# Attention over keys sorted into four residue classes, in plain float32 on row and column tiles of the array

### What does this kernel compute?

```python
DIL_PATTERNS = ((128, 1), (512, 4), (2048, 16))     # window, dilation
# 12 heads of 64. For each pattern, query t attends keys t, t-dil, ..., t-window:
s = q @ k.T * HEAD_DIM ** -0.5 - slope * (t_q - t_k)
o, lse = softmax(s) @ v, logsumexp(s)
mix = sum over patterns of softmax(lse over patterns) * o
h = x @ a_w_in                                       # q, k, v (768 columns each), memory queries
mo = softmax(qm @ mk.T * HEAD_DIM ** -0.5) @ mv      # 4 memory heads
x = layer_norm(ALPHA * x + concat(mix, mo) @ w_out)
x = layer_norm(ALPHA * x + (silu(x @ w_gate) * (x @ w_up)) @ w_down)
```

### Which lines change?

The keys beyond the last 256 positions are sorted by residue mod 4 (`key_order`), and the own rows too (`TURNED_ROWS`), through the whole kernel; the output is sorted back. Each class of 32 queries meets 256 far keys of its own class and the last 256, so 512 instead of 1024, and the bias table halves. S, T and A take a pair of heads: scores are matmuls of a 64 x 32 tile of queries against 256 columns of keys, values are matmuls of 128 x 32 tiles of the transposed probabilities against 64 columns. Queries, keys, values and probabilities are kept as float32 in one piece, with no high and low part. The division by the softmax sum moves from the probabilities to the output rows, and one transpose (R) takes the fold's place. The value projection of the last eight heads goes in one pass of 512 columns instead of two of 256. Rooms change: split pairs 4 to 6, raw tiles 4, 4, 6, 4 to 5, 4, 6, 2. The place of the steps and of the splits among them is set anew. The core of the diff (S, T, A and the splits of K, Q and V replace the functions shown above; their removed lines are left out):

```diff
-    units += [("k", 0), ("k", 1)] + [("v", 1, i) for i in range(2)] + [("k", 2), ("k", 3)]
-    units += [("v", 2, i) for i in range(2)] + [("k", 4), ("k", 5)]
+    units += [("k", 0), ("k", 1)] + [("v", 1, i) for i in range(4)] + [("k", p) for p in range(2, NPAIR)]
...
+    s += [("v", 1, 0), ("T", "m0", 0), ("T", "m0", 1), ("v", 1, 1), ("A", "m0", 0), ("A", "m0", 1), ("S", 1)]
+    s += [("v", 1, 2), ("R", "m0"), ("T", 0, 0), ("T", 0, 1), ("v", 1, 3), ("A", 0, 0), ("A", 0, 1)]
+    s += [("v", 1, 4), ("R", 0), ("T", 1, 0), ("T", 1, 1), ("v", 1, 5), ("A", 1, 0), ("A", 1, 1)]
+    s += [("v", 1, 6), ("R", 1), ("v", 1, 7)]
+    s += [("k", 2, 0), ("k", 2, 1), ("k", 3, 0), ("S", 2), ("k", 3, 1), ("T", 2, 0), ("T", 2, 1), ("S", 3)]
+    s += [("k", 4, 0), ("A", 2, 0), ("A", 2, 1), ("T", 3, 0), ("T", 3, 1), ("k", 4, 1), ("R", 2), ("A", 3, 0), ("A", 3, 1), ("S", 4)]
+    s += [("k", 5, 0), ("R", 3), ("T", 4, 0), ("T", 4, 1), ("k", 5, 1), ("A", 4, 0), ("A", 4, 1), ("S", 5), ("R", 4)]
+    s += [("wo", 0, 6), ("wo", 0, 7), ("T", 5, 0), ("T", 5, 1), ("wo", 0, 0), ("wo", 0, 1), ("A", 5, 0), ("A", 5, 1), ("wo", 0, 2),
+          ("R", 5), ("wo", 0, 3), ("wo", 0, 4), ("wo", 0, 5)]
...
-RAW0, RAW_K, RAW_X, RAW_V = 4, 4, 6, 4
-PAIR0, PAIR_B, PAIR_X = 4, 2, 2
+RAW0, RAW_K, RAW_X, RAW_V = 5, 4, 6, 2
+PAIR0, PAIR_B, PAIR_X = 6, 2, 2
...
+CLASSES = 4
+SIDE = P // CLASSES
+FIRST_FAR = (0, 1, 3, 4)
+TURNED_ROWS = np.arange(P).reshape(SIDE, CLASSES).T.reshape(-1)
+def key_order():
+    far = [np.arange(c, S - 2 * P, CLASSES) for c in range(CLASSES)]
+    rest = [np.concatenate([far[c][P:], far[c + 1][P:]]) for c in (0, 2)]
+    near = [np.arange(S - 2 * P, S - P), S - P + TURNED_ROWS]
+    return np.concatenate([far[0][:P], rest[0], far[1][:P], far[2][:P], rest[1], far[3][:P]] + near)
+def key_tiles(c):
+    return (FIRST_FAR[c], FIRST_FAR[c] + 1, NCORES - 2, NCORES - 1)
...
-    K = [[at(f"K{i}{h}", [P, S], F32R, R_K + (8 * i + 4 * h) * KB) for h in range(2)] for i in range(2)]
+    K = [at(f"K{i}", [P, NCORES, P], F32, R_K + 4 * i * KB) for i in range(4)]
...
-    PT = at("PT", [P, KT, 2 * P], F32R, R_PT)
+    PT = [at(f"PT{i}", [P, 4, P], F32, R_PT + 2 * KB * i) for i in range(4)]
...
+                per, n = (2, 512) if g[:2] == ("v", 1) else (4, M)
...
+                mm = three(group_bank(g, n), xh, xl, *part(u, k % per * n, n), *end)
...
+        if g[0] == "mv":
+            dst, src = mV[:, g[2], :], group_bank(g, M)
+        elif g[1] == 0:
+            dst, src = V[:, 0, g[2], :], group_bank(g, M)
+        else:
+            dst, src = V[:, 1:3, g[2], :], group_bank(g).rearrange("p (j d) -> p j d", d=M)
+        nc.scalar.activation(dst, src, ACT.Copy).then_inc(sem("value_out"), 1)
...
+        if g[0] == "mk":
+            ins = nc.vector.tensor_copy(mK[:, g[2], :], group_bank(g, M))
+        elif g[0] == "k":
+            if g == ("k", 0, 0):
+                dve.wait_ge(sem("unit_low"), LAST_EARLY + 1)
+            if g[1] >= 4:
+                dve.wait_ge(sem("scores"), TEAM_AT[g[1] - 4] + 1)
+            ins = nc.vector.tensor_copy(K[g[1] % 4][:, 4 * g[2]:4 * g[2] + 4, :], group_bank(g).rearrange("p (c t) -> p c t", t=P))
...
+    def S_pe(pe, q):
+        i = TEAM_AT[q]
+        L = int(q == "m1")
+        pe.wait_ge(sem("q_low_tiles"), L + 1)
+        if i == 0:
+            pe.wait_ge(sem("q_high_tiles"), 1)
         if i and not L:
+            pe.wait_ge(*logits(TEAMS[i - 1], 1))
+        if is_mem(q):
             pe.wait_ge(*group_out(("mk", L, 1)))
+            for t in range(2):
+                for hd in range(2):
+                    mm = nc.tensor.matmul(bank(score_bank(q) + hd, M, t * M), Q[own[hd], NPAIR + t, :], mK[own[hd], t, :], start=True, stop=True)
         else:
+            pe.wait_ge(*group_out(("k", q, 1)))
+            for far in (False, True):
+                for c in range(CLASSES):
+                    keys = FIRST_FAR[c] if far else NCORES - 2
+                    for hd in range(2):
+                        b = score_bank(q) + hd
+                        mm = nc.tensor.matmul(ps[sides[c], 512 * b + (0 if far else M):512 * b + (M if far else 2 * M)], Q[own[hd], q, sides[c]],
+                                              K[q % 4][own[hd], keys:keys + 2, :], start=True, stop=True)
         mm.then_inc(sem("scores"), 1)
...
+    def T_pe(pe, q, s):
+        i = TEAM_AT[q]
+        pe.wait_ge(*probs(q, s))
         if i:
+            pe.wait_ge(sem(f"turned_out{s}"), i)
+        for t in range(4):
+            mm = nc.tensor.transpose(bank(turn_bank(q) + s, P, t * P), Pr[buffer(q, s)][:, t * P:t * P + P], ident[:, :])
+        mm.then_inc(sem("turned"), 1)
+    def turned_probs(q, s):
+        return bank(turn_bank(q) + s).rearrange("p (t q) -> p t q", q=P)
+    def T_act(act, q, s):
+        i = TEAM_AT[q]
+        if s == 0:
+            act.wait_ge(sem("turned"), 2 * i + 1)
+            if i >= 2:
+                act.wait_ge(sem("weighted"), 2 * i - 3)
+            nc.scalar.activation(PT[buffer(q, 0)][:, :, :], turned_probs(q, 0), ACT.Copy).then_inc(sem("turned_out0"), 1)
+    def T_dve(dve, q, s):
+        i = TEAM_AT[q]
+        if s == 1:
+            dve.wait_ge(sem("turned"), 2 * i + 2)
+            if i >= 2:
+                dve.wait_ge(sem("weighted"), 2 * i - 2)
+            nc.vector.tensor_copy(PT[buffer(q, 1)][:, :, :], turned_probs(q, 1)).then_inc(sem("turned_out1"), 1)
+            dve.wait_ge(*probs(q, 1))
+            cs = slice(columns(q, 0)[0], columns(q, 1)[-1] + 1)
+            nc.vector.reciprocal(rden[:, cs], den[:, cs]).then_inc(sem("inverse"), 1)
+    def A_pe(pe, q, s):
+        i = TEAM_AT[q]
+        pe.wait_ge(sem(f"turned_out{s}"), i + 1)
+        if s == 0 and i >= 2:
+            pe.wait_ge(sem("mix_low"), i - 1)
+        out = 512 * out_bank(q)
+        if is_mem(q):
+            L = int(q == "m1")
             pe.wait_ge(*group_out(("mv", L, 1)))
             if L:
+                pe.wait_ge(sem("gelu"), 1)
+            for m in range(2):
+                h = 2 * m + s
                 for t in range(2):
+                    for cs in sides:
+                        mm = nc.tensor.matmul(ps[cs, out + HD * h:out + HD * h + HD], PT[buffer(q, s)][:, 2 * m + t, cs],
+                                              mV[:, t, HD * h:HD * h + HD], start=t == 0, stop=t == 1)
         else:
+            h = 2 * q + s
+            pe.wait_ge(*group_out(("v", min(h // 4, 1), KT - 1)))
+            for t in range(4):
+                for c, cs in enumerate(sides):
+                    mm = nc.tensor.matmul(ps[cs, out + HD * s:out + HD * s + HD], PT[buffer(q, s)][:, t, cs],
+                                          V[:, h // 4, key_tiles(c)[t], h % 4 * HD:h % 4 * HD + HD], start=t == 0, stop=t == 3)
         mm.then_inc(sem("weighted"), 1)
...
+    def A_dve(dve, q, s):
+        i = TEAM_AT[q]
+        if s == 0:
+            return
+        dve.wait_ge(sem("weighted"), 2 * i + 2)
+        dve.wait_ge(sem("inverse"), i + 1)
+        if i >= 2:
+            dve.wait_ge(sem("rows_turned"), i - 1)
+        if is_mem(q):
+            for m in range(2):
+                src = bank(out_bank(q), P, m * P).rearrange("p (h d) -> p h d", d=HD)
+                dst = rows[i % 2][:, m * P:m * P + P].rearrange("p (h d) -> p h d", d=HD)
+                inverse = rden[:, columns(q, 0)[0] + m:columns(q, 0)[0] + m + 3:2]
+                ins = nc.vector.tensor_tensor(dst, src, inverse.unsqueeze(2).to_broadcast([P, 2, HD]), ALU.mult)
+        else:
+            src = bank(out_bank(q), P).rearrange("p (h d) -> p h d", d=HD)
+            dst = rows[i % 2][:, 0:P].rearrange("p (h d) -> p h d", d=HD)
+            ins = nc.vector.tensor_tensor(dst, src, rden[:, columns(q, 0)[0]:columns(q, 1)[-1] + 1].unsqueeze(2).to_broadcast([P, 2, HD]), ALU.mult)
+        ins.then_inc(sem("head_rows"), 1)
     def mix_tiles(q):
         return slice(NPAIR, KT) if is_mem(q) else slice(q, q + 1)
     def mix_bank(q):
         n = 2 if is_mem(q) else 1
+        return bank(out_bank(q), n * P, M).rearrange("p (t q) -> p t q", q=P)
+    def R_pe(pe, q):
+        i = TEAM_AT[q]
+        pe.wait_ge(sem("head_rows"), i + 1)
         for t in range(2 if is_mem(q) else 1):
+            mm = nc.tensor.transpose(mix_bank(q)[:, t, :], rows[i % 2][:, t * P:t * P + P], ident[:, :])
+        mm.then_inc(sem("rows_turned"), 1)
...
-        keys = np.concatenate([np.zeros((S - P * (c + 1), D), x.dtype), x[0:P * (c + 1)]], 0)
+        keys = np.concatenate([np.zeros((S - P * (c + 1), D), x.dtype), x[0:P * (c + 1)]], 0)[key_order()]
```

More of the change, by code:

```diff
@@ L143, in units_of @@
         last = 1 if kind == "mv" else KT - 1
-        return [UNIT_OF[kind, step[1], i] for i in range(2)] if step[2] == last else []
+        return [UNIT_OF[kind, step[1], i] for i in range(4 if step[:2] == ("v", 1) else 2)] if step[2] == last else []
     if kind == "q":
@@ L172 @@
 FIRST_LATE = UNIT_OF["d", 0, 12]
[L173 to L176, removed]
```

(134 more changed lines are left out.)

256 lines of the change are left out of this document (57 added, 199 removed), and 40 rows, old and new, of tables (HIGHS_AT, LOWS_AT).

### Where does the old version spend its time?

How to read it: one execution, slowest core, us unless ns; L and a number is a source line. 1 busy time by engine, 2 the same in 40 slices (tenths; PEclk the granted TensorE clock), 3 DMA queues, 4 the chain that set the end, 5 groups by cost and what they waited for, 6 DMA issues and landing times.

```text
span 495.3 us, 6787 instructions; the slowest of 8 cores (493.1 to 495.3 us)
## 1 busy us (share of the span) xinstructions
PE 468.2 (95%) x2546; PEld 399.1 (81%) x2546; DVE 381.3 (77%) x507; ACT 310.3 (63%) x423; POOL 19.7 (4%) x16
## 2 busy tenths in 40 slices
PE   7999999999999999887999999998987999999993
PEld 4899889999899998676788888887865688888882
DVE  5686655663466436779899898999998879998985
ACT  4765365443344325656877877758874688878871
POOL 0000000000000000200000200110013000030000
PEclk9999999999999999988999999999998999999998
DMA  8998321232113242699999999999999999999201
GB/s 243 328 334 297 124 96 48 74 133 81 44 54 118 86 169 86 220 314 338 344 312 323 343 344 307 339 341 326 324 337 339 321 332 334 345 315 337 71 0 42
DMA packets 32020, 114.75 MB, mean 232 GB/s; under 512 B 3690, under 2 KB 4074, under 8 KB 31988
## 3 DMA queue, kind: packets, MB, share of 16 engines
q1 hardware_dynamic: 29672, 107.77, 65.6%
q10 hardware_dynamic: 2316, 6.55, 4.3%
HBM read 113.78 MB, written 0.52 MB: 231 GB/s over the span
## 4 chain that ended last, share of the span: by engine, by line
PE 83%; DVE 10%; DMA 3%; ACT 2%; issue 2%; SPq 1%; ACTq 0%; DVEq 0%
PE ps L492 24%; PE ps L494 24%; PE ps L493 24%; DVE low L474 5%; DMA raw<-xT 3%; PE ps L762 2%; PE ps L813 2%; PE ps L499 1%; PE ps L1058 1%; PE ps L702 1%; PE ps L701 1%; PE ps L852 1%; DVE PT L782 1%; SPq L449 1%; PE ps L1147 1%
## 5 line engine op out<-in xcount | busy, mean ns | idle before, releaser
L474 DVE TENSOR_TENSOR low<-raw,high 128x1024 fp32r<-128x1024 f32 x190 | 228.7, 1255 | 12.5 <-ACT high L469 11.8
L469 ACT ACTIVATE high<-raw 128x1024 fp32r<-128x1024 f32 x190 | 194.6, 1059 | 32.2 <-PE ps L494 29.3
L492 PE MATMUL ps<-high,rTh 128*128 128x512 f32 (+1 forms) x208 | 81.7, 393 | 3.1 <-DVE rTl L986 2.3
L494 PE MATMUL ps<-high,rTl 128*128 128x512 f32 (+1 forms) x208 | 80.3, 386 | 0.0
L493 PE MATMUL ps<-low,rTh 128*128 128x512 f32 (+1 forms) x208 | 80.2, 386 | 0.0
L492 PE MATMUL ps<-high,xTh 128*128 128x256 f32 (+1 forms) x208 | 61.4, 295 | 2.2 <-DVE low L474 1.1
L493 PE MATMUL ps<-low,xTh 128*128 128x256 f32 (+1 forms) x208 | 60.5, 291 | 0.0
L494 PE MATMUL ps<-high,xTl 128*128 128x256 f32 (+1 forms) x208 | 60.5, 291 | 0.0
L492 PEld LDWEIGHTS ps<-high,rTh 128*128 128x128 f32 x208 | 39.1, 188 | 11.6 <-DVE rTl L986 3.0
L494 PEld LDWEIGHTS ps<-high,rTl 128*128 128x128 f32 x208 | 39.1, 188 | 8.1
L493 PEld LDWEIGHTS ps<-low,rTh 128*128 128x128 f32 x208 | 39.1, 188 | 7.4
(11 more groups left out here) (129 smaller groups left out, 709.7 us busy)
## 6 DMA issues: line engine op xcount, KB each, us to landing
raw<-w SPq DMA_DIRECT2D x190, 512.0 KB, 14.8
B<-bias ACTq DMA_DIRECT2D x12, 512.0 KB, 3.5
raw<-xT SPq DMA_DIRECT2D x8, 512.0 KB, 11.5
raw<-memT SPq DMA_DIRECT2D x4, 512.0 KB, 9.5
wsT<-wsT SPq DMA_DIRECT2D x1, 768.0 KB, 11.6
X<-x SPq DMA_DIRECT2D x1, 512.0 KB, 3.5
out<-X SPq DMA_DIRECT2D x2, 256.0 KB, 2.0
folds<-folds ACTq DMA_DIRECT2D x1, 96.0 KB, 8.0
```

What stands on the lines that cost most here:

```text
L469: nc.scalar.activation(high, raws[RAW_SLOT[u]][:, :], ACT.Copy).then_inc(sem("unit_high"), 1)
L474: nc.vector.tensor_tensor(low, raws[RAW_SLOT[u]][:, :], high.bitcast(F32), ALU.subtract).then_inc(sem("unit_low"), 1)
L492: nc.tensor.matmul(dst, xh, wh, start=first, stop=False)
L494: return nc.tensor.matmul(dst, xl, wh, start=False, stop=last)
```

### How fast was the old version?

| | |
|---|---|
| time, median of 3 runs | 500.45 us (498.77 to 508.45) |
| the profiled execution: its time, its span | 497.13 us, 495.3 us |
| PE, PEld | 468.2 us (95%), 399.1 us (81%) |
| DVE, ACT | 381.3 us (77%), 310.3 us (63%) |
| DMA | 114.75 MB, mean 232 GB/s |
| spans of the 8 cores | 493.1 to 495.3 us |

### What did the forecast say?

TensorE was taken to bound attention, the DMA engines the stage from 215 us. Pairs of heads 14 us, wider value projection 2 and waits 1 gave about 17 us off 500.45: 483 us, 8 times in 10 between 470 and 499.

### Faster or slower?

Run time went down by 4.9%.

The kernel after took 480.12 us (median of 6 runs, 473.52 to 487.28), the kernel before 499.61 us beside it. No run took 480 us: in three of the six all cores kept a mean clock of 0.98 to 0.99 and it took 474 us, in the other three two or four cores were at 0.94 and it took 486 to 487. The ratio of the runs without such cores, 474.3 against 498.4 us, is 0.951, interval 0.947 to 0.954. That is not all of it. In two of three later series, which ran on three chips, the same kernel was run again and took 506.59 us against 498.69 (ratio 1.014, 1.009 to 1.019) and 505.86 against 497.62. The difference lies in TensorE's granted clock, so it has to be told beside the time: about 0.98 of full speed over the run in the first case, 0.89 in the others.

The account below looks back on a forecast made before the run.

Parts of the forecast that it names:

- The pair of heads: Attention stage, TensorE: a pair falls from 6.4 to 4.1 us, so the stage saves 14 us.
- imperfect packing: Attention scores and values: 48 small matmuls with own weight loads won't pack perfectly, so 2.9 us a pair together.
- 16 matmuls of 256 columns one after another: Rival in attention: tiles run serially, a pair's scores take 5.7 us, about 518 us in all; slower by over 2%: 0.12.
- The 2 us of the wider value projection: Value projections: 512 columns at 0.227 us each instead of twice 256 at 0.119 save 2 us.
- The waits of the last heads: Scores' wait on VectorE, 2.6 us: perhaps half of it, 1 us, is saved.
- Their saved splits are worth little there: Attention stage, about 60 to 215 us: VectorE and ScalarE work about half the time, so saving their splits brings little.
- the last stage would start and end earlier by as much: Stage from 215 us, DMA engines at 0.99 and more: same weights moved, so it shifts earlier by what TensorE saves.

### Why was the prediction right on the gain, and what it left out?

The forecast was 483 us, 17 us less, 8 times in 10 between 470 and 499, with 0.70 on a gain of over 2%. The median was 480.1 us, but that it lies so near is luck: three runs took 474 us and three 486 to 487, with part of the cores at a lower clock, and none took 480. At the clock that the forecast took for granted the gain was 24 us (474.3 against 498.4), and 21 to 27 us on each of the six cores that kept it in the profiled execution. By the medians of the cores it came from the start (1.3 us), the attention stretch (13.3) and the stretch from there to the gate matmuls of the SwiGLU network (11.5), less 1.4 us at the end. And when the unchanged kernel was run again in two later series, it took 506.6 and 505.9 us against 498.7 and 497.6, outside the forecast's range, as said below.

**The main cause is the halving of the keys.** Attention's matmuls ran on the engine that sets the end there, and there are now half as many scores, transposes and values. When the kernel before was given half the keys, with nothing else changed, its attention stretch fell from 139.3 to 126.4 us, and the whole by 14 us (485.0 against 499.1). The changed kernel has 126.0 us. The tiles are what lets each class of queries have its own keys; by themselves they save nothing, as a pair of heads takes 3.2 us in plain float32 on tiles and 3.1 in fp32r on the whole array for as many keys. So 14 of the 24 us are shown to be the halving. The other 10 lie between the first output matmul and the first gate matmul (35.5 us with half the keys alone, 25.8 in the changed kernel).

**The pair of heads was mis-sized twice.** The forecast put it at 6.4 us before and 4.1 after, saving 14 us in six pairs. From start to start it was 5.8 and 3.2 us, 3.4 with the edges, saving 14 to 16 us; that the two errors cancel in part is luck. Before, the transposes were taken from a row's busy time, 1.04 us a head; the timeline has 0.79, the rest being the last one's tail, in which the next matmul already runs. After, scores and values were put at 2.9 us, 1.5 of it for imperfect packing, and took 2.05. That the tiles pack was shown for the values: with the matmuls of one tile in a row the pair's values took 2.34 us instead of 1.03, and the attention stretch 6.8 us more. For the scores two in a row on one tile changed little (1.09 us instead of 1.02), but 16 matmuls of 256 columns one after another would take 5.7 us at the 1.4 ns a column of the fold before, and they took 1.02. The Trainium skill, page "TensorEngine Tiling (Array Packing)", section "Key Properties", says that different tiles can load weights and multiply in parallel; the trace agrees, in plain float32 too.

**The 2 us of the wider value projection were right**: put back to 256 columns, the stretch grew by 2.3 us.

**The waits of the last heads were the term most undersized.** The forecast gave them 1 us. Between the first output matmul and the first gate matmul the kernel before took 37.3 us and after 25.8. Some 5 of these 11.5 us are attention's own matmuls, of which the kernel before leaves 7 us for that stretch and the changed one 2 (estimates from the paces of a pair); they belong to the pairs. But 6.1 us on core 7 were waits of TensorE for VectorE's work on the last heads: the minimum of the scores, the turned probabilities, the keys and the sums. In the changed kernel none of them is left on that core, and 1.2 us at most on any; in exchange the wait for the norm's rows grew from 1.0 to 3.3 us there, so some 4 us are gained where 1 was forecast. Halving the keys alone did not take them away: it left 35.5 us, with 8.5 of such waits. What did is open. With the last pair's scores moved two matmul groups later and its transposes one, only 0.4 us came back, so that part of the order isn't the reason. The shorter chains per pair (no scaling, no high and low copies), the pairing and the rest of the order remain, and weren't tried apart.

**"Their saved splits are worth little there", said of VectorE and ScalarE, was too strong.** With each copy of keys and values made four times and of turned probabilities twice, which brings back about as much of their work as the change took away, the attention stretch grew by 6.7 us, 6.1 of it waits of a pair's scores. So the length of a chain ahead of a matmul counts there even where the engine has room.

**The step that fails in general is that the last stage would start and end earlier by as much.** It holds at equal clock: the last stretch, from the first gate matmul on, took 254.1 us before and 255.5 after. But in the later series it took 288 us, since the granted clock went to 0.81, between the two levels of 1.2 and 2.4 GHz, on all but a few cores 7 to 14 us after the gate matmuls began, and stayed there for most of the rest. That eats the 24 us and 8 more: 506.6 us, ratio 1.014. The kernel before, run in the same series, kept 0.98 on all cores in 19 of 21 executions. In one execution two cores of the changed kernel were spared and took 469 and 474 us beside 500 and more on the other six; the kernel before took some 494 on each core, so the work itself is 20 to 25 us shorter. The Trainium skill, page "TensorE: Matmul & The Clock Gate", Part 1, tells of a peak-current limiter that holds a die at 13/16 of the clock, 0.8125. The level agrees with the 0.81 of the traces; the extent does not always: in one execution of the first series the four cores of a die were held together, but in others two cores alone, and once cores 4 and 5 were spared with 6 and 7 of their die held. Here the measurement decides.

What in the change brings this level on is open. It isn't the restart of the gate matmuls at 1.2 GHz alone: with TensorE kept busy ahead of them, six to eight cores had 0.81 all the same (503.9 us), two of them, in the profiled execution, from 38 us on. It isn't that TensorE had no pause: with 7.6 us of pause ahead of the output projection 0.81 followed (516.8 us). The kernel before with half the keys kept 0.98 (485.0 us) with an attention stretch as short and as dense, so that alone isn't it. Whether it is the float32 tiles, or the order of loads and splits, wasn't tried; nor is it known why the first series was largely spared, where in three of six executions only two or four cores had the lower mean clock, in the profiled one from 375 us on.

### What carries over to other kernels?

Small matmuls on disjoint tiles of the array overlap, also in plain float32, if neighbours in the order go to different tiles: 16 of 256 columns took 1.02 us. That makes it worth sorting rows so that each group meets only its own keys. The gain is the work left out, so estimate it by leaving the work out of the old kernel. Take paces from the starts of a timeline and not from busy times, and count separately the stretch where the last chains have no other work between them. When TensorE is dense on all cores, read the granted clock of every run, and repeat the comparison in another series before calling a few per cent a gain.

### What did the runs show of the hardware that was not expected?

A granted clock of 0.81 that came 7 to 14 us after the gate matmuls began and held for most of the rest cost about 33 us (288 against 254 to 256 us in the last stretch), in the changed kernel and every one derived from it in three later series, while the kernel before kept 0.98 on all cores in 19 of its 21 executions beside them, and on six cores in the other two. It came to pairs of cores: 2 and 3 alone in the first profile (0.944 over the run, from 375 us), and all but 4 and 5 in another; in one execution of the first series it was all four of a die (0.943 to 0.947). In the later profiles the two cores of a pair reached it within 0.3 us of each other, each by its own time (222.4 and 222.2 us for cores 2 and 3, 226.7 and 226.5 for 4 and 5 in one of them). It is not bound to one stage: with TensorE kept busy ahead of the gate matmuls, cores 0 and 1 had it from 38 to 198 us as well, and attention took 144 us instead of 126. Two matmuls in a row on one 64 x 32 tile cost next to nothing (1.02 to 1.09 us for 16), four in a row on a 128 x 32 tile more than doubled it (1.03 to 2.34 us).
